# Own rows in three sets of column quarters, two sets finished between later picks

## The edit

From the gates on, the own rows are three sets: A and B of 32 prompt rows, S of the 4 sample rows padded to 32. A set lies on 128 partitions as four quarters of 256 columns, so each product is four matmuls of 32 rows and 256 columns. The output product of A is made first; those of B and S are spread between A's transposes, query and scores. A routing unit now holds four heads of one set; the order is A, A, S, B, B, still 68 picks, and units 0 and 1 belong to A. The last stage of A stands beside picks 33 to 43, that of S beside picks 45 to 55, that of B follows the last pick. The rows of x and the selection matrices are loaded as quarters on a semaphore of their own. The core of the diff (in `finish`, the steps of TensorE):

```diff
-        "b_proj": [("b_out", 2)], "out0": [("out_out", 2)], "out1": [("out_out", 2)], }
+        "b_proj": [("b_out", 3)], "out0": [("out_out", 3)], "out1": [("out_out", 3)], }
...
+SET_A, SET_B, SET_S = 0, 1, 2
+OUT_BANK, SUM_BANK = (2, 3, 0), (0, 0, 3)
+SET_OF, GROUP_OF = [SET_A, SET_A, SET_S, SET_B, SET_B], [0, 1, None, 0, 1]
+SAMPLE_UNIT = SET_OF.index(SET_S)
+FINISHED = [SET_A, SET_S, SET_B]
...
-    for u, first, end in ((1, 0, 8), (2, 9, 19), (3, 19, 30), (4, 31, 42)):
+    first = {s: next(i for i, (u, k) in enumerate(items) if SET_OF[u] == s) for s in range(3)}
+    after = {s: max(i for i, (u, k) in enumerate(items) if SET_OF[u] == s) + 1 for s in range(3)}
+
+    def query(at, s, g):
+        for j, kind in enumerate(("query", "query_copy", "turn", "turn_copy")):
+            beside[at + (0, 1, 1, 2)[j]].append((kind, s, g))
+
+    def scored(at, u):
+        beside[at].append(("score", u))
+        beside[at + 1].append(("score_copy", u))
+
+    query(0, SET_A, 1)
+    scored(2, 1)
+    query(4, SET_B, 1)
+    query(7, SET_S, 1)
+    scored(13, 2)
+    for s, at in ((SET_A, 10), (SET_S, 11), (SET_B, 12)):
+        beside[at] += [("value", s), ("value_copy", s)]
+    beside[15] += [("rep", SET_S)]
+    beside[17] += [("rep", SET_B)]
+    scored(23, 3)
+    scored(34, 4)
+    for u, begin, end in ((1, 4, 12), (2, 14, 24), (3, 25, 35), (4, 36, 47)):
         for j in range(ROUTE_PARTS):
-            beside[first + j * (end - first) // ROUTE_PARTS].append(("part", u, j))
-    first = items.index((SAMPLE_UNIT + 1, 0))
-    for j, k in enumerate((1, 2, 4, 5, 7, 9, 11, 12, 13)):
-        beside[first + k].append(("sample", j))
-
-    def both(what, j):
-        return [(what, j), (what + "_copy", j)]
-
-    steps = both("query", 0) + both("turn", 0) + both("score", 0) + both("repeat", 0)
-    steps += [("part", 0, j) for j in range(ROUTE_PARTS)]
-    steps += both("query", 1) + both("turn", 1) + both("score", 1)
-    steps += both("sample_query", 0) + [("query", 2)]
+            beside[begin + j * (end - begin) // ROUTE_PARTS].append(("part", u, j))
+    for s in (SET_A, SET_S):
+        for j, k in enumerate((1, 2, 3, 4, 5, 7, 8, 9, 11)):
+            beside[(after[s] if s == SET_A else after[SET_A] + 12) + k].append(("finish", s, j))
...
+    def routed(first, end):
+        return [("part", 0, j) for j in range(first, end)]
+
+    def queried(s):
+        return [("query", s, 0), ("query_copy", s, 0), ("turn", s, 0), ("turn_copy", s, 0)]
+
+    steps = [("out", SET_B, 0, 3), ("rows", SET_A), ("hfT", SET_A), ("out", SET_B, 3, 5), ("query", SET_A, 0), ("query_copy", SET_A, 0),
+             ("out", SET_B, 5, 8), ("turn", SET_A, 0), ("turn_copy", SET_A, 0), ("out", SET_S, 0, 2), ("score", 0), ("score_copy", 0),
+             ("rep", SET_A), ("rows", SET_B), ("out", SET_S, 2, 8)]
+    steps += routed(0, 3) + [("hfT", SET_B)] + routed(3, 6) + queried(SET_B) + [("rows", SET_S)] + routed(6, 9)
+    steps += [("hfT", SET_S)] + queried(SET_S) + routed(9, ROUTE_PARTS)
...
-                load(sel[:, :], "sel", "tables_in")
+
+                sp.wait_ge(S("pool_step"), 3)
+                for a in range(4):
+                    r, cols = slice(QUAD * a, QUAD * (a + 1)), slice(QCOLS * a, QCOLS * (a + 1))
+                    for s in (SET_A, SET_B):
+                        sp.dma_start(x[r, s, :], d["x_own"][rows_in(s), cols]).then_inc(S("own_in"), 16)
+                    few = slice(QUAD * a, QUAD * a + OS)
+                    sp.dma_start(x[few, SET_S, :], d["x_own"][CH:R, cols]).then_inc(S("own_in"), 16)
+                    sp.dma_start(spreadS[few, a, :], d["sel"][CH:R, P:2 * P]).then_inc(S("own_in"), 16)
 
...
+                def quarter_step(bank, first, rows, w, c, start, stop):
+
+                    for a in range(4):
+                        last = nc.tensor.matmul(ps[QUAD * a:QUAD * (a + 1), bank, first:first + QCOLS], rows,
+                                                quarters(w, a)[:, c, :], start=start, stop=stop)
                     return last
...
+                def out_product(s, begin, end):
+                    pe.wait_ge(S("mergedT_in"), s + 1)
+                    for c in range(begin, end):
+                        last = quarter_step(OUT_BANK[s], 0, mergedT[:, c, rows_in(s)], out_w, c, c == 0, c == KD - 1)
+                    if end == KD:
+                        last.then_inc(S("out_out"), 1)
+
+                b_projected(SET_A)
+                b_projected(SET_B)
+                merged_turned(SET_A)
+                b_projected(SET_S)
+                merged_turned(SET_B)
                 await_panel("out0")
                 await_panel("out1")
...
+                out_product(SET_A, 0, KD)
+                merged_turned(SET_S)
...
+                def rows(s):
+
+                    pe.wait_ge(S("out_done"), s + 1)
+                    for b in range(2):
+                        last = turned(ps[:, OUT_BANK[s], P * b:P * (b + 1)], x[:, s, P * b:P * (b + 1)], P)
                     last.then_inc(S("hf_turned"), 1)
-
...
+                    pe.wait_ge(S("ffn_squared"), s + 1)
+                    nc.tensor.matmul(ps[:, 7, 480 + s:481 + s], quad, small[:, 40 + s:41 + s], start=True, stop=True
+                                     ).then_inc(S("ffn_joined"), 1)
...
+                def query_of(s, g):
+                    n = nth("query", s, g)
+                    for i in range(2):
+                        await_panel(f"query{2 * g + i}")
+                    w = [panel(f"query{2 * g + i}", KD, 512) for i in range(2)]
+                    pe.wait_ge(S("hfT_in"), s + 1)
+                    if n:
+                        pe.wait_ge(S("qT_in"), n)
+                    else:
+                        pe.wait_ge(S("mergedT_in"), 3)
                     for c in range(KD):
-                        last = sample_turned(ps[:, 1, OS * c:OS * (c + 1)], hf[sr, c * P:(c + 1) * P])
...
                     if j == 1:
-
-                        pe.wait_ge(S("sample_summed"), 2)
-                        pe.wait_ge(S("score_in"), SAMPLE_UNIT + 1)
-                        for c in range(KD):
-                            last = sample_turned(ps[:, 7, OS * c:OS * (c + 1)], x[sr, c * P:(c + 1) * P])
-                        last.then_inc(S("sample_turned"), 1)
-                        pe.wait_ge(S("ple_value_in"), 1)
-                        pe.wait_ge(S("qT_in"), PAIRS)
-                        for n in range(2):
-                            last = accumulate(nc, ps[sr, 1 + 2 * n, :], [(pT[:, c, sr], ple_proj[:, c, HALF * n:HALF * (n + 1)])
-                                                                         for c in range(2)])
-                        last.then_inc(S("sample_value_out"), 1)
-                    if j in (3, 4):
-
-                        n = j - 3
-                        if n == 0:
-                            await_panel("ple0")
-                        pe.wait_ge(S("sample_hpT_in"), 1)
-                        accumulate(nc, ps[sr, 4 + n, :], [(hpTs[:, c, :], ple_gate[n][:, c, :]) for c in range(KD)]
-                                   ).then_inc(S("sample_gate_out"), 1)
+                        pe.wait_ge(S("ple_value_in"), 3)
+                        pe.wait_ge(S("rep_in"), 3)
+                        for b in range(2):
+                            pe.wait_ge(S("peer_added"), 2 * n + b + 1)
+                            turned(ps[:, (2, 5)[b], 0:P], x[:, s, P * b:P * (b + 1)], P
+                                   ).then_inc(S("peer_turned"), 1)
+                    if j == 2:
+                        pe.wait_ge(S("ple_squared"), 2 * n + 2)
+                        joined(60, 484)
+                    if j == 4:
+                        await_panel("ple0")
+                        for part in range(2):
+                            for i, c in enumerate(2 * a + b for b in range(2) for a in range(4)):
+                                if part == 0 and i % 4 == 0:
+                                    pe.wait_ge(S("hpT_in"), 2 * n + i // 4 + 1)
+                                for a in range(4):
+                                    last = nc.tensor.matmul(ps[QUAD * a:QUAD * (a + 1), (2, 4)[part], 0:P], hpT[:, c, :],
+                                                            quarters(ple_gate, a)[:, c, P * part:P * (part + 1)],
+                                                            start=i == 0, stop=i == KD - 1)
+                            last.then_inc(S("ple_out"), 1)
+                    if j == 7:
...
+                    for a in range(4):
+                        last = nc.tensor.matmul(ps[QUAD * a:QUAD * (a + 1), SUM_BANK[s], QCOLS * (s % 2):QCOLS * (s % 2 + 1)],
+                                                diag[:, i % 4, :], buf[:, i % BUFS, D + QCOLS * a:D + QCOLS * (a + 1)],
+                                                start=i == first_pick(s), stop=i == last_pick(s))
                     last.then_inc(S("expert_used"), 1)
...
```

(89 more changed lines are left out.)

657 lines of the change are left out of this document (280 added, 377 removed), and 5 rows, old and new, of the table beside.

## The computation

```python
x = x + merged @ w_out                       # merged: two gated attention branches
h = rmsnorm(x, g_ffn)                        # PEER: product-key retrieval of experts
q = (h @ w_query).reshape(rows, 8, 2, 128)
s = einsum('nhpd,hpkd->nhpk', q, sub_keys)   # 128 keys per half
top_s, top_i = top_k(s, 16); best = top_k(sums of the 16 x 16 pairs, 16)
a = gelu(einsum('nd,nhkd->nhk', h, expert_u[idx]))
x = x + einsum('nhk,nhkd->nd', softmax(best) * a, expert_v[idx])
x = x + sigmoid(rmsnorm(x, g_ple) @ w_ple_gate) * (p @ w_ple_proj)
y = rmsnorm(x, g_final)                      # D_MODEL 1024, 512 + 32 rows, float32
```

## The kernel as it stood

| | before |
|---|---|
| profiled execution, time | 461.36 us |
| its span, slowest core (all: 452.4 to 459.6) | 459.6 us |
| PE, DVE, ACT, POOL busy | 80%, 48%, 27%, 20% |
| software DMA queue (gathers) | 71.31 MB, 45.4% of 16 engines' span |
| hardware DMA queue | 54.44 MB, 37.2% |
| picks' matmuls (L958) | 97.3 us busy, 862 ns each |
| picks' dot products (L1648) | 78.4 us busy, 1226 ns each |

### One profiled run, no edit

How to read it: one execution, slowest core, us unless ns; L and a number is a source line. 1 busy time by engine, 2 the same in 40 slices (tenths; PEclk the granted TensorE clock), 3 DMA queues, 4 the chain that set the end, 5 groups by cost and what they waited for, 6 DMA issues and landing times.

```text
span 459.6 us, 5451 instructions; the slowest of 8 cores (452.4 to 459.6 us)
## 1 busy us (share of the span) xinstructions
PE 367.4 (80%) x2092; PEld 173.9 (38%) x2092; DVE 220.7 (48%) x576; ACT 124.1 (27%) x278; POOL 93.2 (20%) x85
## 2 busy tenths in 40 slices
PE   3999899999999999798677686655666667599683
PEld 3999866753354344244333233101110110121132
DVE  1962251011701461148376776767676444644642
ACT  4833051132441332115213112130012000402524
POOL 1600000000000000000523443434344444431100
PEclk9989999999888999899988867966555557889888
DMA  7999441079997799999799999999999999999601
GB/s 197 326 334 324 166 109 74 1 210 323 334 282 258 216 296 289 321 327 327 239 322 344 347 339 338 344 345 309 338 340 344 342 339 344 352 302 349 259 1 23
DMA packets 17361, 126.09 MB, mean 274 GB/s; under 512 B 2700, under 2 KB 3476, under 8 KB 5672
## 3 DMA queue, kind: packets, MB, share of 16 engines
q0 software_dynamic: 9792, 71.31, 45.4%
q1 hardware_dynamic: 7544, 54.44, 37.2%
HBM read 125.11 MB, written 0.88 MB: 274 GB/s over the span
## 4 chain that ended last, share of the span: by engine, by line
PE 45%; DMA 36%; DVE 6%; issue 6%; SPq 4%; ACT 2%; POOL 0%; ACTq 0%; DVEq 0%
DMA expert_rows<-in_uv,idx 26%; PE banks L133 15%; PE banks L958 6%; DMA sel<-in_sel 5%; PE banks L616 3%; DMA ring<-in_out 3%; DMA expert_rows<-in_uv,idxS 2%; PE banks L443 2%; PE banks L474 2%; SPq L329 2%; PE banks L789 2%; PE banks L623 2%; PE banks L533 2%; PE banks L539 2%; PE banks L535 2%
## 5 line engine op out<-in xcount | busy, mean ns | idle before, releaser
L958 PE MATMUL banks<-expert_rows,diag 128*64 128x512 f32 x256 | 97.3, 862 | 62.7 <-DVE diag L1595 62.6
L1648 DVE SCALAR_TENSOR_TENSOR expert_rows<-expert_rows,hf_rep 128x1024 f32<-128x1024 f32 x64 | 78.4, 1226 | 69.4 <-DMA expert_rows<-in_uv,idx 69.0
L433 POOL DMA_INDIRECT expert_rows<-in_uv,idx x64 | 78.3, 1224 | 133.6 <-PE banks L958 109.6
L958 PEld LDWEIGHTS banks<-expert_rows,diag 128*64 128x64 f32 x256 | 16.9, 172 | 130.7 <-DVE diag L1595 121.6
L1239 ACT ACTIVATE act<-pre 128x1 f32<-128x1 f32 x68 | 13.7, 202 | 149.7 <-DVE expert_rows L1648 149.5
L424 POOL MEMSET qTS<- 128x576 f32 x1 | 0.6, 579 | 184.3 <-DVE x_own L1497 184.3
L1595 DVE TENSOR_SCALAR diag<-const,act,g 128x64 f32<-128x64 f32 x64 | 19.9, 310 | 3.5 <-ACT act L1239 3.4
L836 PE MATMUL banks<-ring,hfT 128*64 128x256 f32 x128 | 15.7, 383 | 2.0 <-issue 2.0
L616 PE MATMUL banks<-ring,h_tail 128*64 128x512 f32 x64 | 17.2, 663 | 0.0
L450 PE MATMUL banks<-latent_high,h_high 128*128 128x288 f32 x40 | 7.9, 335 | 7.4 <-ACT latent_high L1028 7.4
L857 PE MATMUL banks<-ring,hfT_sample 128*32 128x128 f32 x256 | 12.1, 348 | 0.9 <-issue 0.9
(11 more groups left out here) (310 smaller groups left out, 594.8 us busy)
## 6 DMA issues: line engine op xcount, KB each, us to landing
ring<-in_gate SPq DMA_DIRECT2D x4, 2048.0 KB, 16.5
ring<-in_query SPq DMA_DIRECT2D x4, 2048.0 KB, 19.1
ring<-in_out SPq DMA_DIRECT2D x2, 2048.0 KB, 11.6
ring<-in_bk SPq DMA_DIRECT2D x4, 512.0 KB, 14.0
ring<-in_up SPq DMA_DIRECT2D x1, 2048.0 KB, 21.0
ring<-in_bv SPq DMA_DIRECT2D x1, 2048.0 KB, 23.9
ring<-in_bq SPq DMA_DIRECT2D x1, 2048.0 KB, 28.3
ring<-in_mla_cache SPq DMA_DIRECT2D x1, 2048.0 KB, 10.5
```

The lines of the kernel that those rows point to most:

```text
L433: nc.gpsimd.indirect_dma_start(buf[:, i % BUFS, :], None, d["uv"], bass.IndirectOffsetOnAxis(which, 0)).then_inc(S(f"expert_in{i % BUFS}") ...
L958: last = nc.tensor.matmul(ps[64 * n:64 * n + 64, 0, :], diag[:, i % 4, :], vector, start=i == 0, stop=i == len(items) - 1)
L1648: nc.vector.scalar_tensor_tensor(row, row, 1.0, (repS if step[1] == SAMPLE_UNIT else rep)[:, :], ALU.mult, ALU.mult, accum_out=pre[:, i % ...
```

## Timing with the edit

New time over old: 1.0268, so slower.

The kernel with the change takes 478.16 us (median, 476.78 to 478.9) against 465.81 us before: ratio 1.0268, 95% interval 1.0206 to 1.033, so 2.7% slower. The forecast was 463 us, range 456 to 469. The profiled execution took 478.9 us, its span is 477.1 us against 459.6. The profiled execution before took 461.36 us, less than each of the four timed ones (463.01 to 467.46), so the traces differ by more (15.7 us on the mean of the cores' spans) than the medians do (12.4 us).

A forecast was written before the change was run, and what follows sets the result against it. The prediction took the kernel as bound by transfers from the output weights' landing to the last picks, so idle DMA and the tail counted. Terms: -3 +2 +2.5 -2.5 -1 -2 = -4 us, so 463 us, range 456 to 469.

The forecast's parts named there:

- The bound: From the output weights' landing to the last picks: bound by transfers, 337 GB/s at a share of 0.99 over the long stretch.
- the times of the start: Around the output product and unit 0's routing: slot release near 214 us, first gather near 224 us instead of 218.35.
- 6 us of idle DMA, against some 4 before: Before the first gather: DMA idles between query panel 2's landing and the slot release near 214 us; cost 2 to 3 us.
- query panel 2: At the start, one of the two panels set A's query needs; claimed landed near 208 us, before the release near 214.
- hidden behind panels still in transit: At the start: the first gather, near 224 us instead of 218.35, was to be covered by panel loads still running.
- the two interleaved finishes: Between picks: both were to move at least twelve picks ahead of the end; 3 us given back, 2 charged.
- the 3 us given back: Late picks: moving the finishes earlier was to recover 3 us of about 5 us idle at 425 to 438 us.
- the 2 us charged for the second finish: Between picks: the additional interleaved finish was to cost 2 us.
- The tail: Last added sum to the end, 16.7 us before: half-wide elementwise steps, twice the gate instructions; about 2.5 us less.
- 1 us from the last picks: At the last picks: narrower picks were to save about 1 us.
- The 2 us credited to shorter projections and earlier tables: Shorter A and B projections and earlier tables were to save 2 us.
- The rival named in the prediction: At the first gather: its lateness isn't hidden, shifts all picks by 6 us, 470 us; slower by over 1% had 0.18.

## Looking back

### Why the prediction was wrong

**The outcome and its main cause.** The change made the kernel 2.7% slower (478.16 against 465.81 us) because the order of the new steps leaves the DMA engines idle in a stretch that is bound by transfers. Idle transfers are the time that the 16 DMA engines stand idle between the output product and the last pick; on the mean of the eight cores they grew from 8.1 to 25.8 us, and the last pick came 18.6 us later; the shorter tail gave 3.1 us back. The stage, from the first matmul of the output product to the end, grew from 271.0 to 286.4 us. Less the idle transfers, the way to the last pick was 240.9 us before, 241.8 after and at most 243.9 in every kernel traced, so little else than idle transfers grew. With the changed sets and matmuls kept and only the order of the steps altered (output product finished before set A's query, routing of unit 0 not interrupted, value products and spreads set apart over picks 18 to 28), the kernel took 1.0003 of the time before (0.9955 to 1.0051), where the changed kernel on the same chip took 1.0208 (1.0141 to 1.0275). That reordered kernel still had 16.7 us of idle transfers and a stage of 279.8 us; as the kernel before has no trace on that chip, what it would have taken on the first chip, and whether the narrow matmuls cost something there, stays open.

**The bound was named rightly.** The prediction took the picks as bound by transfers, counted idle DMA and the tail, and left the narrower pick matmuls out. They fell from 97.3 to 66.0 us busy with no gain.

**The failed step: the times of the start were right, the idle transfers at the start were mis-sized.** The prediction put the release of the slots that the last query panel and the last gate panel wait for near 214 us and the first gather near 224: they came at 215.6 and 225.4. But it charged "6 us of idle DMA, against some 4 before", a cost of 2 to 3 us; the idle transfers at the start were 13.0 us against 1.5. Two errors made this. It let query panel 2 land near 208 us, while the DMA share was already 0.04 from 204 us on, as the whole stage ran ahead of it: an earlier landing only lengthens a wait whose end is set by TensorE. And it took an idle stretch on one core (3 us at a share of 0.19) into its base of some 4 us; seven of the eight cores had 0.5 to 1.5 us at the start.

**Two conditions hold one hole.** The prediction treated late panels and late gather as separate terms, the second "hidden behind panels still in transit". The runs show that they overlap. With the output product finished before set A's query, so that the panels are released early, the stage was 5.4 us shorter and idle at the start went from 13.0 to 8.1 us; with the routing of unit 0 undisturbed alone the first gather came 4.7 us earlier and nothing was gained (286.8 against 286.4 us); both together left 4.3 us idle at the start. The stage with both was 5.9 us shorter, hardly more than with the first alone, as idle transfers in the early picks (up to 330 us) grew from 9.9 to 13.4 us. (These stages were taken on another chip than the first; the changed kernel's own differs by 2.6 us between two chips.)

**The term that was missing, a second failed step.** Within the picks the prediction looked for stalls only at the two interleaved finishes (the last stages of sets A and S), and put all other steps there at nothing. The finishes cost little: idle transfers in the late picks fell from 5.2 to 2.9 us, near the 3 us given back, and the 2 us charged for the second finish were not seen. What it passed over are the steps beside picks 10 to 17: three value products, the scores of the sample unit (5.07 us of TensorE), and two spreads (products that copy a set's rows to the partitions of its pairs) of 3.78 us, each followed by a copy on ScalarE that stands before the next Gelu. The scores now stand one pick ahead of the routing step that reads them, where they stood three picks ahead, and VectorE waited 6.42 us for them. In the early picks 9.9 us of transfers were idle against 1.4 before. With the spreads and value products alone moved ahead of the first pick, 3.2 us were left and the stage was 5.1 us shorter (281.3 us). With these and both edits of the start together it was 285.3 us, 15.8 of them idle in the early picks: the block then stood open behind the earlier first gather.

**The tail** was forecast 2.5 us shorter, with 1 us from the last picks; it is 3.1 us shorter from the last dot product to the end, and 1.7 us from the first sum after the last pick (15.0 against 16.7). The 2 us credited to shorter projections and earlier tables were not seen: the first output matmul begins at 185.1 us on the mean of the cores, 184.8 before.

**The rival named in the prediction**, a late gather that shifts all picks by 6 us to 470 us (463 and 6 are 469), had the direction but not the cause: with the first gather 4.7 us earlier and the panels still late, nothing was gained.

**A rival that is only in part answered: the clock.** Narrow picks leave TensorE less busy, and the granted clock from 280 to 320 us was 0.65 against 0.73 before (mean of the cores). With four more matmuls behind each pick, on another chip, it was 0.75, and the stage took 290.0 us with 13.5 us of early idle transfers; but on the slowest core the spreads still ran 3.78 us, against 1.99 for one at the full clock, so this doesn't show that the low clock has no part in the idle transfers of the early picks. It isn't enough for them: the reordered kernel of the first paragraph ran those picks at a lower clock still (0.64 from 240 to 320 us, against 0.71) with 6.0 us in place of 9.9. The Trainium skill, page "TensorE: Matmul & The Clock Gate", section "Part 1: The HAM clock gate", says that the lower clock is the default and activity releases it. The trace agrees: after 4.05 us of waiting for its panels set A's query ran 6.38 us, in a window with a granted clock of 0.50 (the lower level), while set B's, of the same size, took 3.64 us at 1.00.

### What to carry to other kernels

In a stage bound by transfers, write down for each load and gather what lets it be issued, and look for the stretch in which none of them can be: one missing release and one late index together make the hole, and mending one of them alone may show nothing, as the earlier gather did here. Buffers cover a limited piece of foreign work, here by an estimate six gathers or some 19 us (six times 1.05 MB at 337 GB/s), and work taken out of one place spends that cover in another: a block of some 30 us between the first gather and the first buffer used up left GpSimd waiting 23.55 us. Look too at how far a step stands ahead of the one that reads it, as VectorE takes its steps in order and waits in front of a pick. Small work moved between picks is better priced by the longest piece that an engine does before the pick's own step, at the clock that holds there (here 3.78 us for a spread that takes 1.99 at the full clock), than by its sum.

### What the hardware showed that was not expected

- Gathers and panel loads share the transfers. With the routing of unit 0 undisturbed the first gather was issued 4.7 us earlier and met panels in transit: its rows were used 12.8 to 16.0 us after it was issued, where it took 7.9 to 10.1 us without that edit, and the stage was no shorter. The Trainium skill, page "DMA: Bandwidth & Descriptors", section "Issuing engines are not separate DMA queues", says that transfers started by any engine run on the same 16 DMA engines and interleave; this run agrees.
- TensorE, busy for a whole window of 6 us, can have a mean granted clock of 0.81. On the first chip this held for stretches in the first 190 us (core 0 of the changed kernel, 52 to 58 us: 6.00 us busy at 0.81), and the output product and the queries ran at up to 1.00; on the other chips it often held there too (the reordered kernel, 198 to 204 us: 6.00 us busy at 0.81), though not on every core. Set A's query (64 matmul records) took 4.39 us at 0.81, where set B's took 3.64 at 1.00.
